# Encoder layer on eight cores: a ring of gate rows in the merge, up weights fetched during it, and up units moved across the borders of the last stage

**Trace summary.** One profiled execution on the slowest core, in us unless ns is written; L12 is line 12 of the kernel. 1 busy time (PEld: TensorE's weight loads), 2 busy tenths in 40 slices (PEclk: granted clock), 3 DMA queues, 4 the chain that ended last, 5 costly groups with the idle time before them and its releaser, 6 DMA issues.

```text
span 2948.9 us, 44569 instructions; the slowest of 8 cores (2923.2 to 2948.9 us)
## 1 busy us (share of the span) xinstructions
PE 2564.5 (87%) x13515; PEld 1229.9 (42%) x13780; DVE 1384.7 (47%) x2213; ACT 1275.2 (43%) x2190; POOL 376.6 (13%) x303
## 2 busy tenths in 40 slices
PE   6889999995888879988894788876799999999998
PEld 3444333332444335544552344433244444444443
DVE  5666567774666335655564566642031231231221
ACT  5666666664777656576564122222020120120220
POOL 2111000000000001331233544430000000000000
PEclk9999999997999989999997899988899999999999
DMA  6446322224223367646774676649511011011010
GB/s 148 130 129 115 77 71 72 72 72 118 78 69 83 116 177 202 176 137 199 178 192 138 211 261 219 227 135 191 88 72 72 1 72 60 13 72 40 33 58 29
DMA packets 283331, 339.07 MB, mean 115 GB/s; under 512 B 34400, under 2 KB 244576, under 8 KB 280544
## 3 DMA queue, kind: packets, MB, share of 16 engines
q1 hardware_dynamic: 251344, 293.73, 31.3%
q0 software_dynamic: 31760, 42.47, 9.8%
HBM read 251.74 MB, written 126.88 MB: 128 GB/s over the span
## 4 chain that ended last, share of the span: by engine, by line
PE 73%; ACT 8%; issue 6%; DVE 5%; DMA 5%; another core or an unknown queue 1%; POOL 1%; SPq 0%; ACTq 0%; DVEq 0%; POOLq 0%
PE p_b L1479 15%; PE p_b L1467 15%; PE p_b L349 11%; PE p_b L994 9%; PE p_b L1317 6%; PE p_b L1330 4%; PE p_b L572 4%; PE p_b L363 2%; PE p_b L1090 2%; ACT t_E L681 1%; DMA t_wt<-w_in 1%; DVE t_cpb L447 1%; ACT t_lnb L402 1%; ACT t_lnb L405 1%
## 5 line engine op out<-in xcount | busy, mean ns | idle before, releaser
L349 PE MATMUL p_b<-t_hT,t_wt 128*128 128x512 bf16 x2063 | 493.8, 380 | 16.7 <-DVE t_hT L418 9.6
L1489 ACT ACTIVATE t_rl<-p_b 128x512 f32<-128x512 f32 x256 | 152.8, 597 | 753.7 <-PE p_b L1467 750.3
L1479 PE MATMUL p_b<-t_wdn,t_upT 128*128 128x512 bf16 x2007 | 447.6, 383 | 35.4 <-DMA t_wdn<-w_down 18.7
L1467 PE MATMUL p_b<-t_h2Tt,t_wup 128*128 128x512 bf16 x2007 | 443.0, 380 | 36.8 <-DMA t_h2Tt<-sH2T 31.2
L994 PE MATMUL p_b<-t_hT,t_wt 128*128 128x512 bf16 x1474 | 353.6, 384 | 21.6 <-ACT t_tgb L1004 11.9
L1501 DVE TENSOR_TENSOR t_upT<-t_rl 128x512 bf16<-128x512 f32 x256 | 177.2, 692 | 306.9 <-ACT t_rl L1489 306.9
L1479 PEld LDWEIGHTS p_b<-t_wdn,t_upT 128*128 128x128 bf16 x2048 | 200.9, 98 | 282.1 <-issue 46.0
L1467 PEld LDWEIGHTS p_b<-t_h2Tt,t_wup 128*128 128x128 bf16 x2048 | 200.6, 98 | 277.8 <-issue 37.7
L349 PEld LDWEIGHTS p_b<-t_hT,t_wt 128*128 128x128 bf16 x2112 | 197.3, 98 | 256.6 <-issue 44.3
L1509 DVE TENSOR_TENSOR t_x<-p_b,t_x 128x512 f32<-128x512 f32 x64 | 44.2, 691 | 432.8 <-PE p_b L1479 432.8
L994 PEld LDWEIGHTS p_b<-t_hT,t_wt 128*128 128x128 bf16 x1536 | 143.9, 99 | 165.2 <-issue 27.2
(11 more groups left out here) (128 smaller groups left out, 3074.2 us busy)
## 6 DMA issues: line engine op xcount, KB each, us to landing
y<-t_x SPq DMA_DIRECT2D x16, 2048.0 KB, 6.6
sGT<-t_gob SPq DMA_DIRECT2D x192, 128.0 KB, 5.2
t_gT<-sGT SPq DMA_DIRECT2D x8, 3072.0 KB, 17.7
t_wt<-w_in POOLq DMA_DIRECT2D x17, 1024.0 KB, 13.5
t_xt<-x SPq DMA_DIRECT2D x32, 512.0 KB, 7.5
t_x<-x SPq DMA_DIRECT2D x8, 2048.0 KB, 9.1
t_x<-y SPq DMA_DIRECT2D x8, 2048.0 KB, 7.7
sVB<-t_vst SPq DMA_DIRECT2D x24, 512.0 KB, 3.0
```

The source lines that it names most:

```text
L349: i = te.matmul(a[:, :], lhsT=w[:, kc, u.col:u.col + 128], rhs=src[:, kc, :], start=(kc == 0), stop=(kc == 7))
L1467: ins = te.matmul(bank[u % 3][:, :], lhsT=wup[:, kc, c * 128:(c + 1) * 128], rhs=h2Tt[t % 2][:, kc, :], start=(kc == 0), stop=(kc == 7))
L1479: ins = te.matmul(bank[4 + half][:, :], lhsT=upT[:, c, s * 128:(s + 1) * 128], rhs=wdn[:, c, half * 512:(half + 1) * 512], start=(c == 0), ...
L1489: ac.activation(out=rl[u % 2][:], in_=bank[u % 3][:, :], func=AF.Relu).then_inc(s_rl, 1)
```

**Timings so far.**

| | us |
|---|---|
| time before, median of 3 runs (lowest to highest) | 3240.69 (2954.66 to 3247.04) |
| the profiled execution's own time | 2949.91 |
| its span, slowest core | 2948.9 |
| spans of the eight cores | 2923.2 to 2948.9 |
| TensorE matmul busy | 2564.5 (87%) |
| VectorE / ScalarE / GpSimd busy | 1384.7 (47%) / 1275.2 (43%) / 376.6 (13%) |
| merge, about | 1604 to 1976 |
| MLP, about | 1976 to 2949 |

**Reference program.**

```python
y_br = jnp.einsum('nsbc,bcd->nsbd', branches, w_branch)            # (N, S, 3, D)
gates = jax.nn.sigmoid(gate_logits.reshape(n, s, N_BRANCH, D_MODEL) + b_gate)
x = x + jnp.sum(gates * y_br, axis=2) @ w_out
# squared-ReLU MLP
h2 = rms_norm(x, g_mlp)
x = x + jnp.square(jax.nn.relu(h2 @ w_up)) @ w_down      # D_FF = 4096
```

**Change tried.** The whole gate tiles (two of 24 KB a partition) become a ring of six pieces of 3 KB, one per M step, each holding the rows of the three branches that this step needs. The freed space lets the first two parts of w_up be loaded in 16 pieces by GpSimd's queue during the merge tiles 2 to 5; the first h2 tile of the MLP is loaded after merge tile 1. The first branch-output tile is loaded near the end of branch B, and the last division of branch B (VectorE, GpSimd and its store) is done after the fourth M step. TensorE's waits on the end of branch B move from the start of the merge to the first WA and WB. Every WB step stands behind M steps or, in the last tile, behind an up unit: six up units of the first MLP tile are made inside the last merge tile. In the MLP the first two up units of the next tile are made ahead of the down chains of this one, with 40 instead of 32 rows for the squared units; up units use four PSUM banks instead of three and down chains four instead of two; x and y move in quarters of a tile. The other two parts of w_up are loaded when the last M step has been gated, and the four of w_down after the last WA.

```diff
-        gT = [place("gT%d" % i, [128, 24, TT], BF16, (42, 82)[i]) for i in range(2)]
...
-
-        wup = place("wup", [128, 8, 4096], BF16, 2)
-        wdn = place("wdn", [128, 32, D], BF16, 66)
...
+        oT = [place("oT%d" % i, [128, 12, TT], BF16, (42, 174)[i]) for i in range(2)]
+        NG = 6
+        gR = [place("gR%d" % i, [128, 3, TT], BF16, (54, 57, 60, 63, 200, 203)[i]) for i in range(NG)]
...
+        wup = [place("wup%d" % i, [128, 8, 1024], BF16, (82, 98, 2, 42)[i]) for i in range(4)]
+        wdn = [place("wdn%d" % i, [128, 8, D], BF16, (18, 58, 146, 162)[i]) for i in range(4)]
+        h2Tt = [place("h2Tt%d" % i, [128, 8, TT], BF16, (138, 130)[i]) for i in range(2)]
+        x4 = place("x4", [128, 4, D], F32, 114)
+        NU_ = 40
+        upT = [place("upT%d" % i, [128, TT], BF16, 178 + i if i < 24 else 50 + i if i < 32 else 2 + i)
+               for i in range(NU_)]
...
+        def dve_finish(si):
+            lo = si % 4 * 512
+            ve.wait_ge(s_f2, si + 1)
+            ve.wait_ge(s_Nacc, nacc_at_fin[si])
...
+                        if kf == 192:
+                            for k in range(2):
+                                sy.wait_ge(s_oAo[k], 16 * (NQA // 2))
+                            sy.wait_ge(s_oB, 16 * 4)
+                            sy.wait_ge(s_g, 184)
+                            sp_load_o(0)
...
-        MSCHED = [(0, 1, 2), (3, 4, 5), (6, 7), ()]
-        merge_steps = [("M", 0, dc) for dc in range(8)]
+        MSCHED = [(1, 2), (3, 4, 5), (6, 7), (0,)]
+        merge_steps = [("M", 0, dc) for dc in range(8)] + [("M", 1, 0)]
         for t in range(NTT):
             for s in range(4):
                 merge_steps.append(("WA", t, s))
-                if s >= 1:
-                    merge_steps.append(("WB", t, s - 1))
-                if t + 1 < NTT:
-                    merge_steps += [("M", t + 1, dc) for dc in MSCHED[s]]
-            merge_steps.append(("WB", t, 3))
+                t2 = t + 1 if s < 3 else t + 2
+                if t2 < NTT:
+                    merge_steps += [("M", t2, dc) for dc in MSCHED[s]]
+                elif t == NTT - 1:
+                    merge_steps.append(("U", 0, s))
+                if 4 * t + s >= 1:
+                    merge_steps.append(("WB", (4 * t + s - 1) // 4, (s - 1) % 4))
+        merge_steps += [("U", 0, 4), ("U", 0, 5), ("WB", NTT - 1, 3)]
...
         def pe_merge():
-            te.wait_ge(s_Nacc, len(n_acc))
-            te.wait_ge(s_rD, len(n_acc))
-            te.wait_ge(s_EB, NI)
             te.wait_ge(s_tanh, 192)
...
+                    if m == 3:
+                        dve_finish(7)
...
+                if n % 2 == 1 and 2 <= t < 6:
+                    q = 4 * (t - 2) + n // 2
+                    i, kc = q // 8, q % 8
+                    if q == 0:
+                        gp.wait_ge(s_oB, 16 * 8)
+                    gp.dma_start(out=wup[i][:, kc, :], in_=w_up_d[128 * kc:128 * (kc + 1), 1024 * i:1024 * (i + 1)]
+                                 ).then_inc(s_wup[i], 16)
...
         def sp_merge():
-            def og_loads(t):
...
-
-            def x_loads(t):
+            def load_g(m):
+                t, n = m // 8, m % 8
+                if m >= NG:
+                    sy.wait_ge(s_tb, 3 * (m - NG) + 3)
+                sy.dma_start(out=gR[m % NG][:], in_=GT.rearrange("(b d) p t -> d p b t", b=3)
+                             [n, :, :, t * TT:(t + 1) * TT]).then_inc(s_gR[m % NG], 16)
+
+            def load_x(t):
                 if t >= 2:
                     sy.wait_ge(s_yo[t % 2], 16 * (t // 2))
                     sy.wait_ge(s_h2, 4 * (t - 1))
                 sy.dma_start(out=x3[t % 2][:], in_=x_d[t * TT:(t + 1) * TT, :].rearrange("(s p) d -> p s d", p=128)
                              ).then_inc(s_x3[t % 2], 16)
 
+            sy.wait_ge(s_g, 192)
             for i in range(NGO):
                 sy.wait_ge(s_go[i], 16 * (192 // NGO))
-            for i in range(2):
-                sy.wait_ge(s_oAo[i], 16 * (NQA // 2))
-            sy.wait_ge(s_oB, 16 * 8)
-            sy.wait_ge(s_g, 192)
+            for m in range(NG):
+                load_g(m)
             sy.wait_ge(s_pvB, NI)
-            og_loads(0)
-            x_loads(0)
-            og_loads(1)
+            sp_load_o(1)
+            load_x(0)
+            for kind, t, n in merge_steps:
+                m, j = 8 * t + n, 4 * t + n
+                if kind == "M":
+                    if m + NG < 8 * NTT:
+                        load_g(m + NG)
+                    if m == 3:
+                        sp_store_ob(7)
+                    if m == 5:
+                        load_x(1)
+                    if n == 7 and t + 2 < NTT:
+                        sp_load_o(t + 2)
+                elif kind == "WA" and n == 2 and 1 <= t < NTT - 1:
+                    load_x(t + 1)
+                elif kind == "WB" and n == 2:
+                    sy.wait_ge(s_xadd, 8 * (t + 1))
+                    sy.dma_start(out=y_d[t * TT:(t + 1) * TT, :].rearrange("(s p) d -> p s d", p=128),
+                                 in_=x3[t % 2][:]).then_inc(s_yo[t % 2], 16)
+                elif kind == "WB" and n == 3:
+                    sy.wait_ge(s_h2T, 4 * (t + 1))
+                    sy.dma_start(out=H2T[:, :, t * TT:(t + 1) * TT].rearrange("c p t -> p c t"), in_=h2Ts[t % 2][:]
+                                 ).then_inc(s_ho[t % 2], 16)
+                    if t == 1:
...
+                        sp_load_h(0)
+
+        up_first = lambda t: [32 * t + c for c in range(N_EARLY if t == 0 else 2)]
+        up_rest = lambda t: [32 * t + c for c in range(N_EARLY if t == 0 else 2, 32)]
...
+        def pe_up(u):
+            t, c = u // 32, u % 32
+            if c == 0:
+                te.wait_ge(s_h2t[t % 2], 16 * (t // 2 + 1))
+            if u == 0:
+                te.wait_ge(s_tb, 24 * NTT)
+            if t == 0 and c % 8 == 0:
+                te.wait_ge(s_wup[c // 8], 16 * (8 if c < 16 else 1))
+            if u >= 4:
+                te.wait_ge(s_rl, u - 3)
+            for kc in range(8):
+                ins = te.matmul(bank[u % 4][:, :], lhsT=wup[c // 8][:, kc, c % 8 * 128:(c % 8 + 1) * 128],
+                                rhs=h2Tt[t % 2][:, kc, :], start=(kc == 0), stop=(kc == 7))
+            ins.then_inc(s_up, 1)
+
+        def pe_mlp():
+            for u in up_rest(0):
+                pe_up(u)
             for t in range(NTT):
                 if t + 1 < NTT:
...
+                    for u in up_first(t + 1):
+                        pe_up(u)
...
                 te.wait_ge(s_upT, 32 * (t + 1))
                 for s in range(4):
                     for half in range(2):
                         k = 8 * t + 2 * s + half
-                        if k >= 2:
-                            te.wait_ge(s_y4, k - 1)
+                        if k == 0:
+                            te.wait_ge(s_xadd, 8 * NTT)
+                        if k == 2:
+                            te.wait_ge(s_h2T, 4 * NTT)
+                        if k >= 4:
+                            te.wait_ge(s_y4, k - 3)
...
                         ins.then_inc(s_dn, 1)
+                if t + 1 < NTT:
+                    for u in up_rest(t + 1):
+                        pe_up(u)
...
+        def dve_square(u):
+            t, c = u // 32, u % 32
+            ve.wait_ge(s_rl, u + 1)
+            if u >= NU_ and (c == 0 or c == NU_ - 32):
+                ve.wait_ge(s_dn, 8 * ((u - NU_) // 32 + 1))
...
+            ve.tensor_tensor(out=upT[u % NU_][:], in0=rl[u % 2][:], in1=rl[u % 2][:], op=ALU.mult).then_inc(s_upT, 1)
...
         def pool_mlp():
-            gp.wait_ge(s_tr3, 4 * NTT)
...
+
             gp.wait_ge(s_tb, 24 * NTT)
-            gp.wait_ge(s_h2T, 4 * NTT)
-            gp.wait_ge(s_yo[1], 16 * (NTT // 2))
-            for i in range(4):
-                gp.dma_start(out=wup[:, :, 1024 * i:1024 * (i + 1)],
-                             in_=w_up_d[:, 1024 * i:1024 * (i + 1)].rearrange("(kc p) n -> p kc n", p=128)
-                             ).then_inc(s_wup[i], 16)
-            for i in range(4):
-                gp.dma_start(out=wdn[:, 8 * i:8 * (i + 1), :],
-                             in_=w_dn_d[1024 * i:1024 * (i + 1), :].rearrange("(c p) n -> p c n", p=128)
-                             ).then_inc(s_wdn[i], 16)
+            load_up(2)
+            load_up(3)
+            gp.wait_ge(s_wa, 8 * NTT)
+            load_down(0)
+            gp.wait_ge(s_yo[0], 16 * (NTT // 2))
+            load_down(1)
+            load_down(2)
+            load_down(3)
...
+            sy.wait_ge(s_ho[0], 16 * (NTT // 2))
+            sy.wait_ge(s_ho[1], 16 * (NTT // 2))
+            sp_load_h(1)
+            sy.wait_ge(s_yo[0], 16 * (NTT // 2))
+            sy.wait_ge(s_yo[1], 16 * (NTT // 2))
             sy.wait_ge(s_h2, 4 * NTT)
-            sy.wait_ge(s_wa, 8 * NTT)
-            sy.wait_ge(s_z, 8 * NTT)
-            h_load(0)
-            x_load(0)
```

(95 more changed lines are left out.)

111 lines of the change are left out of this document (63 added, 48 removed).

**Forecast.** The prediction took TensorE to bound the kernel from the merge on; savings of 28, 22, 34, 16 and 12 us sum to 112 us, taking the profiled 2949.91 us to 2838 us, range 2795 to 2890.

**Effect.** The edit saved 3.0% of the run time.

The changed kernel takes 2862.86 us (median of four runs, 2857.15 to 2872.00). Its ratio to the kernel before is 0.9698, 95% interval 0.967 to 0.9726: 3.0% faster, about 89 us of the 2952.9 us of the kernel before (mean of 2954.66 and 2951.13). The median of 3240.69 us that stands ahead of the prediction, and all runs of the experiment without weight pieces, hold executions in which a die ran at a lower granted clock; ratios use the other executions alone, and of that experiment only cores 4 to 7 of one execution are read. The profiled execution took 2872.00 us.

A forecast was written before the change was run, and what follows sets the result against it.

The forecast's parts named there:

- five places: Merge's entry, transposes, border, the 91 us after it, and down chains: 28, 22, 34, 16 and 12 us saved.
- The entry: At the merge's start TensorE waits 39.2 us for the branch-output tile; loading it earlier was to save 28 us.
- The transposes' waits: In the merge, transposes wait 30.9 us for ScalarE's normalised rows; work in front of each was to save 22 us.
- The border and the late weights: Six up units fill the 37 us after the merge, 34 saved; fewer, earlier weight loads in the next 91 us, 16.
- The look-ahead: In the MLP, down chains wait 14.6 us for squared units; two up units in between were to save 12 us.
- Little elsewhere: Outside the places counted, little loss was expected, since DMA was under 0.9 busy in the merge's first part.
- the later x load: In each merge tile, a new x tile, now loaded later, may hold the output projection for some us.
- the rival that the forecast itself had named: GpSimd's 16 weight loads and later x loads crowd the merge's queues: 15 us lost per tile, about 2960 us; no separate chance.
- its second term: In the merge, the transposes' waits of 30.9 us for ScalarE's normalised rows, of which 22 us were to be saved.
- third and fourth: Border of 37 us filled by six up units, 34 us saved; late weights and low clock in the next 91 us, 16.

**Where the prediction was right and where it failed.**

**The outcome and its cause.** The forecast was 2838 us, by a sum of 112 us saved at five places; measured were 2862.86 us, inside the stated range of 2795 to 2890, but with other parts than forecast. The kernel got 3.0% faster (ratio 0.9698), about 89 us, because TensorE starts the merge at once (34.4 us from branch B's last matmul to the first branch product before, 0.2 us now, mean of the cores), waits less for the transposes in the merge, and has up units to do while the last squares are made. It did not get faster by fetching weights early. With all eight MLP weight parts loaded behind the merge again, and no up unit inside it, the kernel took 0.9717 of the time before, an interval that overlaps the changed kernel's. Taken apart in steps, by the mean over the cores of one execution each, from branch B's last matmul to the last down matmul: 1340.0 us before; 1284.5 us with neither the early weights, nor the last transposes' new place, nor the look-ahead (up units of the next tile made ahead of this tile's down chains); 1269.7 us with the look-ahead; 1261.0 us with the transposes' place; 1257.5 us with the early weights. The last step, 3.5 us, is no larger than what moving one x load made (3.3 us), so it cannot be told from no gain. Of the first, 55.5 us, 24.9 us lie in the merge's entry and 31.3 us in the merge; which parts of the change made these was not taken apart further. Behind the last down matmul another 3.5 us went (7.9 to 4.4 us), which the forecast did not have.

**What sets the merge now.** This is told by the stretch from the first output projection to the last branch product. Before, TensorE was busy 263 of its 288 us there on the slowest core, at a granted clock of 0.94, and the DMA engines were 0.62 busy. With all weights behind the merge TensorE was busy 243 of 251 us at 0.99, and the DMA share was already 0.87. With the 4 MB of weight pieces added the share is again 0.87, an x tile lands in 21.9 us (8.8 in the kernel before), TensorE waits 52.5 us behind the branch products, and the stretch takes 281.5 us in the mean of the cores against 251.6. With two of three gate rows left out of the loads and the pieces kept, about 15 MB less and the order unchanged, it fell to 247.3 us, with TensorE busy in all of it on the slowest core, and the kernel to 0.9579. Moving the x load one step earlier gave 0.9671, within the interval: waits for x became waits for gate rows. So the amount that is transferred sets it, not the order. Whether the limit is the DMA engines or the memory behind them was not tried.

**The entry, 28 us forecast: right.** From branch B's last matmul to the first output projection it was 60.7 us and is 36.2 us, 24.5 us less, and one branch-product step more (2.6 us) now lies in it: 27.1 us like for like.

**The transposes' waits, 22 us forecast: the waits went, most of the time stayed.** TensorE's wait for the normalised rows fell from 30.9 to 1.4 us, but the merge up to its last transposes went only from 317.9 to 304.2 us once the six up units inside it (10.4 us) are taken off, and 2.6 us of that are the step that moved to the entry. With no weights fetched in the merge it takes 277.4 us, 40.5 us less than before. So 26.8 us of the gain were given to the weight pieces. Putting the last transposes back cost nothing in the changed kernel (0.9692) and 8.7 us where no pieces run. The rest of the 40.5 us was not taken apart: it comes with the other steps that were moved, the finer gate rows and the pace. The forecast had only the waits in this term, but part of the gain is pace: 1283 matmuls took 263.04 us at a granted clock of 0.94 before, and 1266 took 243.32 us at 0.99 with all weights behind the merge, by estimate 16 us less for the same count.

**The border and the late weights, 34 and 16 us forecast: the step that failed.** The forecast counted the time in which TensorE stood still at the border, took nearly all of it as saved by six up units, which are 10.4 us of matmul, and took the fetched weights to cost the merge nothing. In the border, the time beyond its matmuls fell from 36.7 us (92.0 less 32 units) to 17.5, and in the down part 25 us went (869.5 to 840.8, less two units that moved), of which the look-ahead has about half: some 31 us, not 50. Two waits remained: 11 to 20 us for the second h2 tile and 9 to 15 us for down weights, with the DMA engines 1.01 busy. Without the second tile's early units the first was gone and the second grew from 11.3 to 30.1 us. And those 31 us are not a gain of the whole, since the same pieces cost the merge 27 us: net, the early weights and units are worth the 3.5 us above.

**The look-ahead, 12 us forecast: right.** The waits for squared units fell from 14.6 to 1.8 us, and the run that took the look-ahead out lost 14.8 us.

**"Little elsewhere": wrong.** The forecast read the DMA share of the entry, 0.86, as room, and did not ask what the merge would carry once it was shorter. It named the later x load as a risk of some us a tile. Those waits came, 34 to 52 us of VectorE's time, but the place of the load was not their cause. What came was the rival that the forecast itself had named, weight loads that crowd the merge's transfers, at 27 us in all and not at 15 us for each of eight tiles. Without that cost the five places would have given about 109 us (27 at the entry, 38 in the merge, 31 for border and weights, 13 for the look-ahead), so the sum of 112 us was near by luck: its second term was too small and its third and fourth too large.

**A rule beside it.** The Trainium skill's page "DMA: Bandwidth & Descriptors", section "Issuing engines are not separate DMA queues", says that transfers begun by different engines run on the same 16 DMA engines and interleave. The trace is in line with it: the pieces go through GpSimd's queue and the x tiles through SyncE's, and on core 5 x lands in 20.2 us with the pieces and in 13.4 us without them.

**What to carry to other kernels.**

Do not read a DMA share below 1.00 as room for a load that is to be moved into a stage. Here the merge had a share of 0.87 without any weights, and the pieces lengthened it by nearly all of their engine time. Adding the shares beforehand would not have warned: 0.62 of 288 us and 29 us for the pieces are 208 us, 0.85 of the 246 us that TensorE needs (an estimate from these traces). What tells is the changed stage without the load: where TensorE is near its floor and the share near 0.9, expect the load to cost time, as here.

When reordering a step changes one wait and another wait takes its place, as with the x load and the gate rows here, the next run should take bytes away, not move another instruction. Undo the parts in steps from the new kernel to the old: a part that costs nothing to undo alone may be worth its time once the limit that hides it is gone.

**What was not expected of the hardware.**

The pieces hold 4.2 MB, as they land in bf16, and the stretch of 252.9 us without them becomes 280.0 us with them on the same cores. The DMA view gives their queue 10.0% of the 16 engines' time over 290 us on core 3, and 12.0% over 240 us in the run with a third of the gate rows, 29 us in both. So their price was nearly their full engine time although the engines were not fully busy. In the run with a third of the gate rows, at a share of 0.74, the same pieces left TensorE busy in all of the stretch.

SyncE's own issue of a transfer can be long: issuing one x tile took 0.38 us at best and 7.37 us at worst in the changed kernel (median 1.05, against 0.37 in the kernel before), and three gate pieces 13.3 us in one place, with the next request begun only behind them. In the kernel before, at a share of 0.62, the branch-output tiles took 5.1 to 16.0 us to issue, so a busy share alone does not explain it; what does was not tried.
